# A hybrid S5 / sparse-attention layer step: projection loads reordered across two queues, output projection rewritten in three reduced-width terms

## The chip, the cores and the metric
The kernel runs on one core of one Trainium2 chip. The metric is the device time of one launch in microseconds (us). Three runs of the kernel before are known; the profile is of one further execution.

## What is computed
One inference step of one decoder layer for two groups of tokens that share the weights: a prompt of 1024 tokens and 8 sequences of 8 sampled tokens with a past of 4096. All data is float32.

```
z = rmsnorm(x, norm_mix_w) @ w_in            # split: S5 input u, q, six K/V parts, head gates, merge gates
q, k = rope(rmsnorm per head)                # per-head norm and rotary
A = up(glu(gelu(S5(u))));  B = up(gates * (compressed + selected + window attention))
x = x + (sigmoid(g_s5) * A + sigmoid(g_nsa) * B) @ w_out
x = x + square(relu(rmsnorm(x, norm_ffn_w) @ w_ffn1)) @ w_ffn2
```

Besides the new x, the step returns the new K/V rows, the window buffers and the S5 states. The window buffer of a sampled sequence is its old one moved up by 8 rows, with 8 new rows behind: most of it is a plain copy from one place in device memory to another.

## The kernel before, in words
`build` calls one function for each stage, and each stage is a block: all five engines end it before any starts the next. In order: `phase_project`, `phase_s5`, `phase_compress`, `phase_sampled`, `phase_prompt`, a product for the gated linear unit, `phase_merge`, `phase_out`, `phase_ffn1`, `phase_ffn2`. Inside a block the engines run their own instruction streams and meet only at semaphores (`then_inc`, `wait_ge`). SyncE (SP) and ScalarE (ACT) each feed a hardware DMA queue of their own; in the profile SP's is q1 and ACT's q10. An engine that issues a DMA can do nothing else until the issue is through.

**`phase_project`** treats nine tiles of 128 tokens (TT is 8 prompt tiles, tile 8 holds the 64 sampled tokens). For a tile, ACT squares and sums `xt` (L249) and takes the root (L251), DVE takes the reciprocal (L290) and scales to `xn` (L293), PE transposes eight times against `ident` (L369), DVE weighs with `mixw` into `hs` (L300), and PE multiplies by the 1304 columns of `w_qkv` (L375) in parts of 512, 512 and 280 columns over eight chunks of the inner dimension. ACT then empties the three results (L222 to L233) and DVE normalises and rotates the heads (`rotate`, with `normw` and `rope`). Two details order the start. PE's `body(t)` transposes tile t+1 ahead of the product of tile t, and tile 0's product goes chunk by chunk, each chunk waiting for its own weights (`w_ld[c]`). ACT's `body(t)` squares tile t+2 ahead of emptying tile t. The loads of this block:
- SP issues `xt0` (L166), `xt1` (L167) and then the eight chunks of `w_qkv` (L170), 652 KB each; later `xt` tiles wait for `xn_ready` (L175).
- ACT issues `mixw` (L203), three loads for `normw` (L205, L207), `rope` (L209), `ident` (L210), and the two copies of kept window rows from `state_k_win` and `state_v_win` to the outputs (L214), 2016 KB each. Only then does it reach its first square.
- DVE waits for all constants but `ident` ahead of its first `normalise`; PE waits for `ident` ahead of its first transpose.

**`phase_out`** treats the same nine tiles. SP loads `xt` (L2552) and, behind tile 0's, eight chunks of `w_out` (L2556), 512 KB each. GpSimd (POOL) copies a tile of `mergedT` into `mt` (L2566) when the product two tiles back is done, and issues the store of the tile behind it (L2572) after waiting for `x1_set`. PE multiplies: eight chunks by two halves of 512 columns, in plain float32 (L2597), then transposes the tile before (L2586). DVE adds the residual (L2637), ACT squares and takes the root (L2613, L2615), DVE scales (L2640, L2643) and weighs the transposed tile into `hT` (L2627).

`phase_merge` (L2447), `phase_ffn1` (L2718) and `phase_ffn2` (L2874) already use another way to multiply: an operand is split into a high part of type float32r (ScalarE's copy into that type) and a low part (VectorE's subtraction of the high part from the original), and three products high by high, high by low and low by high are accumulated (`TERMS`).

Of the kernel before, what the change touches and what calls it, by code (L numbers as in the profile page):

```python
# [6 lines left out]
F32 = mybir.dt.float32  # L7
I32 = mybir.dt.int32
F32R = mybir.dt.float32r
ALU = mybir.AluOpType  # L10
# [6 lines left out]
P = 128  # L17
# [103 lines left out]
def phase_project(nc, d, r):  # L121


    with ExitStack() as ctx:
# [38 lines left out]
        @block.sync  # L163
        def _(sp):
            x_p = d["x_prompt"].rearrange("a (t p) n -> (a t) p n", p=P)
            sp.dma_start(xt[0][:], x_p[0]).then_inc(x_ld[0], 16)  # L166
            sp.dma_start(xt[1][:], x_p[1]).then_inc(x_ld[1], 16)  # L167
            w = d["w_in"][0, :, OFF_Q:OFF_MIX].rearrange("(c p) n -> p c n", p=P)
            for c in range(DT):
                sp.dma_start(w_qkv[:, c, :], w[:, c, :]).then_inc(w_ld[c], 16)  # L170
            with sp.Fori(0, TT // 2 - 1) as i:
                for k in range(2):

                    sp.wait_ge(xn_ready, 2 * i + k + 1)
                    sp.dma_start(xt[k][:], x_p[ds(2 * i + k + 2, 1)].rearrange("t p n -> (t p) n")).then_inc(x_ld[k], 16)  # L175
            sp.wait_ge(xn_ready, TT - 1)
            sp.dma_start(xt[0][0:NS, :], d["x_sample"].rearrange("b t n -> (b t) n")).then_inc(x_ld[0], 16)
            sp.wait_ge(z_evac, 3 * NT)
            sp.wait_ge(k_copied, NT)
            n = 0  # L180
            flat = lambda name: d[name].rearrange("z a t h c -> (z a t) (h c)")
            for src, c, names in ((k_nat, 0, "k_cmp"), (v_nat, 0, "v_cmp"), (k_nat, 1, "k_slc"), (v_nat, 1, "v_slc")):
                sp.dma_start(flat(names + "_p").rearrange("(t p) c -> p t c", p=P), src[:, 0:TT, c, :]).then_inc(stored, 16)
                sp.dma_start(flat(names + "_s"), src[0:NS, TT, c, :]).then_inc(stored, 16)
                n += 2
            for src, names in ((k_nat, "k_win"), (v_nat, "v_win")):
                sp.dma_start(flat(names + "_p").rearrange("(t p) c -> p t c", p=P),
                             src[:, TT - WIN // P:TT, 2, :]).then_inc(stored, 16)
                new = d[names + "_s"].rearrange("z b w h c -> (z b) w (h c)")
                for b in range(NB):  # L190
                    sp.dma_start(new[b, WIN - TS:WIN, :], src[TS * b:TS * b + TS, TT, 2, :]).then_inc(stored, 16)
                    n += 1
                n += 1


            sp.dma_start(d["v_new"].rearrange("n (c w) -> n c w", c=2), v_nat[0:NS, TT, 1:3, :]).then_inc(stored, 16)
            sp.wait_ge(gates_ready, 1)
            sp.dma_start(d["g_new"], gates[0:NS, TT, :]).then_inc(stored, 16)
            sp.wait_ge(stored, 16 * (n + 2))

        @block.scalar
        def _(act):
            act.dma_start(mixw[:], d["norm_mix_w"].rearrange("z (c p) -> p (z c)", p=P),  # L203
                          allow_slow_non_contiguous=True).then_inc(c_ld[0], 16)
            act.dma_start(normw[:, 0:NH, :], d["normw_q"]).then_inc(c_ld[1], 16)  # L205
            for h in range(NKV):
                act.dma_start(normw[:, NH:HN, :].rearrange("p (b h) c -> p b h c", h=NKV)[:, :, h, :],  # L207
                              d["normw_k"]).then_inc(c_ld[4 + h], 16)
            act.dma_start(rope[:], d["rope"].rearrange("(t p) c f -> p t c f", p=P)).then_inc(c_ld[3], 16)  # L209
            act.dma_start(ident[:], d["identity"]).then_inc(c_ld[2], 16)  # L210

            for n, (state, out) in enumerate((("state_k_win", "k_win_s"), ("state_v_win", "v_win_s"))):
                keep = lambda ap, at: ap.rearrange("z b w h c -> (z b) w (h c)")[:, at:at + WIN - TS, :]
                act.dma_start(keep(d[out], 0), keep(d[state], TS)).then_inc(copied, 16)  # L214

            def evac(t, k):
                act.wait_ge(z_done, 3 * t + 1)
                if behind(t, 2):
# [46 lines left out]

            body(0, 0, 0)
            body(1, 1, 0)
            with act.Fori(1, TT // 2 - 1) as i:
                for k in range(2):
                    body(2 * i + k, k, i)  # L270
# [11 lines left out]
        def _(dve):  # L282
            link = Chain(dve, ch_v)
            dve.memset(eps[:], EPS).then_inc(eps_set, 1)
            for c in (0, 1, 3, 4, 5):
                dve.wait_ge(c_ld[c], 16)

            def normalise(t, k):
                dve.wait_ge(x_rms, t + 1)
# [36 lines left out]
                dve.sem_inc(rope_done, 1)  # L326

            normalise(0, 0)
            weigh(0, 0)
            normalise(1, 1)  # L330

# [6 lines left out]
                    rotate(t - 1, 1 - k)  # L338

            body(0, 0)  # L340
            body(1, 1)
            with dve.Fori(1, TT // 2 - 1) as i:
                for k in range(2):
# [2170 lines left out]
            turns(dve, body)  # L2514


def phase_out(nc, d, r, mergedT, h2T):

    with ExitStack() as ctx:
        sb = lambda name, shape: ctx.enter_context(nc.sbuf_tensor("o_" + name, shape, F32))  # L2520
        sem = ctx.enter_context(Semaphores(nc, "o_"))
        ident = r["ident"]
        w = sb("w", [P, DT, D])
        ffnw = sb("ffnw", [P, DT])
        xt = [sb(f"x{k}", [P, D]) for k in range(2)]
        x1 = [sb(f"x1{k}", [P, D]) for k in range(2)]
        xn = [sb(f"xn{k}", [P, D]) for k in range(2)]
        junk = sb("junk", [P, D])
        mt = [sb(f"mt{k}", [P, DT, P]) for k in range(2)]
        ssum, rms, rstd = sb("ssum", [P, 2]), sb("rms", [P, 2]), sb("rstd", [P, 2])  # L2530
        eps = sb("eps", [P, 1])
        z_ps = [ctx.enter_context(nc.psum_tensor(f"o_z{k}", [P, 2, 512], F32)) for k in range(2)]
        xT_ps = ctx.enter_context(nc.psum_tensor("o_xT", [P, DT, P], F32))
        w_ld = [sem(f"w_ld{c}") for c in range(DT)]
        x_ld = [sem("x_ld0"), sem("x_ld1")]
        (c_ld, mt_set, z_done, x1_set, squared, rooted, xn_set, xT_done, h2_set, eps_set, ch_v) = (
            sem(n) for n in ("c_ld", "mt_set", "z_done", "x1_set", "squared", "rooted", "xn_set", "xT_done", "h2_set", "eps_set", "ch_v"))
        x1_stored = [sem("x1_stored0"), sem("x1_stored1")]
# [21 lines left out]
        @block.gpsimd  # L2560
        def _(pool):
            def body(t, k):

                if behind(t, 2):
                    pool.wait_ge(z_done, t - 1)
                pool.tensor_copy(mt[k][:], mergedT[:, :, ds(t * P, P)]).then_inc(mt_set, 1)  # L2566
                if behind(t, 1):
                    store(t - 1, 1 - k)

            def store(t, k):  # L2570
                pool.wait_ge(x1_set, t + 1)
                pool.dma_start(tile(x1_d, t), x1[k][:]).then_inc(x1_stored[k], 16)  # L2572

            token_tiles(pool, body)
            store(TT, 0)
            pool.wait_ge(x1_stored[0], 16 * (TT // 2 + 1))
            pool.wait_ge(x1_stored[1], 16 * (TT // 2))

        @block.tensor
        def _(pe):  # L2580
            def transposes(t, k):
                pe.wait_ge(xn_set, t + 1)
                if behind(t, 1):
                    pe.wait_ge(h2_set, t)
                for c in range(DT):
                    ins = pe.transpose(xT_ps[:, c, :], xn[k][:, c * P:(c + 1) * P], ident[:])  # L2586
                ins.then_inc(xT_done, 1)

            def body(t, k):
                pe.wait_ge(mt_set, t + 1)  # L2590
                if behind(t, 2):
                    pe.wait_ge(x1_set, t - 1)
                for c in range(DT):
                    if isinstance(t, int) and t == 0:
                        pe.wait_ge(w_ld[c], 16)
                    for b in range(2):
                        ins = pe.matmul(z_ps[k][:, b, :], mt[k][:, c, :], w[:, c, b * 512:(b + 1) * 512],  # L2597
                                        start=(c == 0), stop=(c == DT - 1))
                ins.then_inc(z_done, 1)
                if behind(t, 1):  # L2600
                    transposes(t - 1, 1 - k)

            token_tiles(pe, body)
            transposes(TT, 0)

        @block.scalar
        def _(act):
            act.dma_start(ffnw[:], d["norm_ffn_w"].rearrange("z (c p) -> p (z c)", p=P), allow_slow_non_contiguous=True).then_inc(c_ld, 16)
            act.wait_ge(eps_set, 1)

            def body(t, k):
# [8 lines left out]
        def _(dve):  # L2620
            link = Chain(dve, ch_v)
            dve.memset(eps[:], EPS).then_inc(eps_set, 1)
            dve.wait_ge(c_ld, 16)

            def weigh(t, k):
# [363 lines left out]
def build(nc, d):  # L2989
# [5 lines left out]
    with ExitStack() as whole:  # L2995
# [3 lines left out]
        with ExitStack() as mixers:  # L2999
# [16 lines left out]
            with ExitStack() as sampled:  # L3016
                r["qbd"] = sb("qbd", [P, NB + 1, MR], sampled)
                r["g_rows"] = sb("g_rows", [MR, NB, 3], sampled)
                r["osum"] = sb("osum", [P, NB, DH], sampled)
                r["sel_bias"] = sb("sel_bias", [P, NB, 32], sampled)  # L3020
                phase_compress(nc, d, r, hT_at)
                phase_sampled(nc, d, r)
            r["oT"] = sb("oT", [P, NG, TPAD])
            phase_prompt(nc, d, r)
            yT2 = sb("yT2", [P, FT, TPAD])
# [3 lines left out]
                           tokens(yT2, ft, at, n), tokens(yT2, ft, at, n), 1.0, tokens(yT, ft, at, n), ALU.add, ALU.mult)))  # L3029
            r["yT"] = yT2  # L3030
            phase_merge(nc, d, r, mergedT, hT_at, yT_at)
            phase_out(nc, d, r, mergedT, hT)
        aT_at = nc.sbuf_base
        aT = whole.enter_context(nc.sbuf_tensor("aT", [P, KF, TOK], F32))
        phase_ffn1(nc, d, hT, aT, hT_at, aT_at)
# [34 lines left out]
```

## Time and profile before

| | us |
|---|---|
| runs of the kernel before | 2688.17, 2676.04, 2678.54 (median 2678.54) |
| the profiled execution, its time | 2676.09 |
| the profiled execution, its span (first to last instruction) | 2673.5 |
| PE busy within the span | 2387.7 (89%) |
| mean granted TensorE clock | 0.93 |

The span leaves out 2.6 us around the instructions. The work in the terms of the profile: PE and PEld are TensorE's products and its weight loads, which overlap them; DVE is VectorE, ACT ScalarE, POOL GpSimd, and a q behind an engine's name is its queue or sequencer. A float32 product appears as two MATMUL records with a LDWEIGHTS each, a float32r product as one. Mean durations of matmuls include the pipeline, so the distance from one start to the next says what one costs in a stream.

### The profile page before, as it was taken

What the parts mean: (1) busy time and instruction counts of PE and PEld (TensorE: products, weight loads), DVE (VectorE), ACT (ScalarE), POOL (GpSimd) and SP (SyncE); (2) the same over time, 40 slices, a digit from 0 to 9 for tenths busy, and PEclk for the clock granted to TensorE, in tenths of its full rate; (3) what the DMA queues carried; (4) which work ended last, traced back from release to release, by engine and by line L of the source; (5) the groups of instructions that cost most, each with busy time, mean ns of one, the idle gap of its engine ahead of it and who ended that gap; (6) DMA issues with size and microseconds to landing.
All of it is one profiled execution on the core that took longest, in us unless ns stands there. A gap on an engine that the chain in (4) does not pass through costs nothing. (4 is left out here: it accounts for less than half of the span.)

```text
span 2673.5 us, 44380 instructions
## 1 busy us (share of the span) xinstructions
PE 2387.7 (89%) x17738; PEld 2036.8 (76%) x17738; DVE 1159.6 (43%) x2119; ACT 787.5 (29%) x1505; POOL 212.6 (8%) x285
## 2 busy tenths in 40 slices
PE   4994975999977769999969999897999998999998
PEld 2552765999964458888838888643999998999998
DVE  1552783455534457777722111122222122555554
ACT  1121133344423334545420101011211112444442
POOL 0000231111011223110000000010000000000000
PEclk9997976999958978999979999998999999999999
DMA  5004211333224530000020111221211112112122
GB/s 193 28 0 148 48 29 68 114 138 128 80 115 186 226 117 1 1 1 1 1 63 24 48 47 24 79 79 59 73 39 47 43 43 90 41 48 74 42 79 75
DMA packets 133725, 183.22 MB, mean 69 GB/s; under 512 B 21952, under 2 KB 111745, under 8 KB 125089
## 3 DMA queue, kind: packets, MB, share of 16 engines
q1 hardware_dynamic: 114624, 91.09, 11.9%
q0 software_dynamic: 13664, 85.46, 8.4%
q10 hardware_dynamic: 5312, 4.96, 0.5%
q8 instruction: 85, 1.39, 0.2%
q14 instruction: 40, 0.32, 0.0%
HBM read 162.46 MB, written 23.16 MB: 69 GB/s over the span
## 5 line engine op out<-in xcount | busy, mean ns | idle before, releaser
L2941 DVE TENSOR_TENSOR f_a_lo<-aT,f_a_hi 128x1088 fp32r<-128x1088 f32 x128 | 164.2, 1290 | 100.4 <-ACT f_a_hi L2903 99.2
L1288 PE MATMUL c_h_ps<-c_xT_hi,c_w_hi 64*128 64x256 f32 (+1 forms) x1152 | 199.1, 312 | 0.9 <-ACT c_xb L1415 0.6
L1288 PE MATMUL c_h_ps<-c_xT_lo,c_w_hi 64*128 64x256 f32 (+1 forms) x1152 | 187.6, 292 | 0.0
L1288 PE MATMUL c_h_ps<-c_xT_hi,c_w_lo 64*128 64x256 f32 (+1 forms) x1152 | 187.5, 292 | 0.0
L2874 PE MATMUL f_ps<-f_a_hi,f_w_hi 128*128 128x384 f32 (+1 forms) x768 | 171.9, 332 | 11.0 <-DVE f_a_lo L2941 11.0
L2718 PE MATMUL e_ps<-e_h_hi,e_w_hi 128*128 128x384 f32 (+1 forms) x768 | 170.0, 329 | 11.6 <-DVE e_h_lo L2765 11.6
L2903 ACT ACTIVATE f_a_hi<-aT 128x1088 fp32r<-128x1088 f32 x128 | 141.8, 1112 | 120.3 <-PE f_ps L2874 120.1
L2874 PE MATMUL f_ps<-f_a_lo,f_w_hi 128*128 128x384 f32 (+1 forms) x768 | 170.1, 329 | 0.0
L2874 PE MATMUL f_ps<-f_a_hi,f_w_lo 128*128 128x384 f32 (+1 forms) x768 | 170.1, 329 | 0.0
L2718 PE MATMUL e_ps<-e_h_hi,e_w_lo 128*128 128x384 f32 (+1 forms) x768 | 169.7, 329 | 0.0
L2718 PE MATMUL e_ps<-e_h_lo,e_w_hi 128*128 128x384 f32 (+1 forms) x768 | 169.7, 329 | 0.0
L2755 DVE TENSOR_TENSOR e_w_lo<-aT,e_w_hi 128x1024 fp32r<-128x1024 f32 x32 | 39.2, 1225 | 294.8 <-ACT e_w_hi L2728 294.8
L375 PE MATMUL z_ps<-w_qkv,hs 128*128 128x512 f32 (+1 forms) x432 | 161.2, 533 | 0.0
L2287 ACT ACTIVATE pr_prob<-pr_s_ps,pr_nmax 128x63 f32<-128x63 f32 (+6 forms) x192 | 109.6, 571 | 159.9 <-DVE pr_nmax L2326 158.0
L1517 DVE TENSOR_TENSOR c_xT_lo<-c_t_ps,c_xT_hi 128x512 fp32r<-128x512 f32 (+1 forms) x144 | 93.0, 647 | 142.1 <-ACT c_xT_hi L1408 138.8
L2447 PE MATMUL m_ps<-m_h_hi,m_w_hi 128*128 128x384 f32 (+1 forms) x384 | 134.7, 351 | 18.9 <-DVE m_h_lo L2496 18.9
L2227 PE MATMUL pr_o_ps<-kept,pr_pT 128*128 128x64 f32 x1056 | 148.0, 286 | 1.2 <-DVE pr_pT L2264 0.5
L1288 PEld LDWEIGHTS c_h_ps<-c_xT_hi,c_w_hi 64*128 64x128 f32 x1152 | 138.8, 201 | 10.2 <-issue 5.3
L2227 PEld LDWEIGHTS pr_o_ps<-kept,pr_pT 128*128 128x128 f32 x1056 | 137.7, 202 | 5.0 <-DVE pr_pT L2264 2.5
L2718 PEld LDWEIGHTS e_ps<-e_h_hi,e_w_hi 128*128 128x128 f32 x768 | 131.8, 188 | 11.9 <-issue 11.9
L375 PEld LDWEIGHTS z_ps<-w_qkv,hs 128*128 128x128 f32 x432 | 82.4, 192 | 75.9 <-issue 70.0
L2874 PEld LDWEIGHTS f_ps<-f_a_hi,f_w_hi 128*128 128x128 f32 x768 | 131.5, 189 | 11.3 <-issue 11.3
(469 smaller groups left out, 4860.4 us busy)
## 6 DMA issues: line engine op xcount, KB each, us to landing
aT<-in_w_ffn SPq DMA_DIRECT2D x32, 512.0 KB, 4.0
f_w<-in_w_ffn SPq DMA_DIRECT2D x32, 512.0 KB, 3.5
m_w_g<-in_w_in SPq DMA_DIRECT2D x16, 512.0 KB, 5.2
w_qkv<-in_w_in SPq DMA_DIRECT2D x8, 652.0 KB, 19.8
scratch_x<-o_x POOLq DMA_DIRECT2D x9, 512.0 KB, 4.9
hT<-scratch_x POOLq DMA_DIRECT2D x4, 1152.0 KB, 7.1
scratch_hT_kept<-hT SPq DMA_DIRECT2D x1, 4352.0 KB, 19.5
hT<-scratch_hT_kept SPq DMA_DIRECT2D x1, 4352.0 KB, 14.9
```

What stands on the lines that cost most here:

```text
L375: multiply = lambda b, c: pe.matmul(z_ps[:, b, 0:parts[b][1]], hs[k][:, c, :], w_qkv[:, c, parts[b][0]:sum(parts[b])], start=(c == 0), sto ...
L1288: ins = pe.matmul(h_ps[:, h, 0:n], w1_parts[wp][rows, v, 2 * c + l + CS * half, :], xT[c % RING][xp][rows, l * n + half:l * n + half + n], ...
L1517: dve.tensor_tensor(columns(xT[c % RING][1], b), transposed(b, c), columns(xT[c % RING][0].bitcast(F32), b), ALU.subtract).then_inc(x_low, 1)
L2227: ins = pe.matmul(o_ps[:, g, br, :], pT[u % 2][:, m, :], v_nat[:, t, br, own(g)], start=(m == 0), stop=(m == len(tiles) - 1))
L2287: act.activation(prob[u % AHEAD][:, 0:s.shape[1]], s, ACT.Exp, bias=nmax[:, u:u + 1], accum_out=sums[:, u:u + 1]).then_inc(exp_done, 1)
L2447: pe.matmul(ps[n % 2][:, g, 0:m], w_split[k][g][wp][:, t, :], h[hp][:, t, at:at + m], start=(t == 0 and e == 0), stop=(t == DT - 1 and e = ...
L2718: ins = pe.matmul(ps[k][:, b, 0:cols], w[k][wp][:, c, :], h[hp][:, c, at:at + cols], start=(c == 0 and m == 0), stop=(c == DT - 1 and m == 2))
L2755: dve.tensor_tensor(w[k][1][:], raw[k], w[k][0][:].bitcast(F32), ALU.subtract).then_inc(w_split, 1)
L2874: ins = pe.matmul(ps[f][:, b, 0:cols], w[m % 2][wp][:, k, f * P:(f + 1) * P], a[n % AB][ap][:, at:at + cols], start=(n == 0 and e == 0), s ...
L2903: copy = lambda out, in_: act.activation(out, in_, ACT.Copy)
L2941: dve.tensor_tensor(a_lo[n % AB][:], aT[:, KC * c + k, :], a_hi[n % AB][:].bitcast(F32), ALU.subtract).then_inc(a_split, 1)
```

## The change
Two stages are changed. In `phase_project`, SP issues `ident` behind `xt0`, and the `normw` and `rope` loads behind `xt1`, all ahead of `w_qkv`; ACT keeps only `mixw`. The two copies of kept rows are issued by ACT behind its bodies of tiles 0 and 1. DVE waits for `mixw` only ahead of its first `weigh`, and for `normw` and `rope` behind `body(0)`. In `phase_out` both operands are split, ACT and DVE split the weights chunk by chunk, POOL splits each tile of `mergedT`, and PE makes three products for each one before.

```diff
 phase_project, SP
             sp.dma_start(xt[0][:], x_p[0]).then_inc(x_ld[0], 16)
+            sp.dma_start(ident[:], d["identity"]).then_inc(c_ld[2], 16)
             sp.dma_start(xt[1][:], x_p[1]).then_inc(x_ld[1], 16)
+            sp.dma_start(normw[:, 0:NH, :], d["normw_q"]).then_inc(c_ld[1], 16)
+            for h in range(NKV):
+                sp.dma_start(normw[:, NH:HN, :].rearrange("p (b h) c -> p b h c", h=NKV)[:, :, h, :],
+                              d["normw_k"]).then_inc(c_ld[4 + h], 16)
+            sp.dma_start(rope[:], d["rope"].rearrange("(t p) c f -> p t c f", p=P)).then_inc(c_ld[3], 16)
 phase_project, ACT
-            (the same normw, rope and ident loads, and the two copies of kept rows)
             body(0, 0, 0)
             body(1, 1, 0)
+            for state, out in (("state_k_win", "k_win_s"), ("state_v_win", "v_win_s")):
+                ...
+                act.dma_start(keep(d[out], 0), keep(d[state], TS)).then_inc(copied, 16)
 phase_project, DVE
-            for c in (0, 1, 3, 4, 5):
-                dve.wait_ge(c_ld[c], 16)
             normalise(0, 0)
+            dve.wait_ge(c_ld[0], 16)
             weigh(0, 0)
 ...
             body(0, 0)
+            for c in (1, 3, 4, 5):
+                dve.wait_ge(c_ld[c], 16)
             body(1, 1)
 phase_out
+        over = lambda name, shape, at: nc.alloc_sbuf_tensor_at("o_" + name, shape, F32R, offset=at)
+        w_lo_at = nc.sbuf_base
         w = sb("w", [P, DT, D])
+        w_split = [over("w_hi", [P, DT, D], w_at), over("w_lo", [P, DT, D], w_lo_at)]
-        mt = [sb(f"mt{k}", [P, DT, P]) for k in range(2)]
+        mt = [[...(f"o_mt_hi{k}", [P, DT, P], F32R)), over(f"mt_lo{k}", [P, DT, P], mt_at + k * DT * P * 4)]
+              for k in range(2)]
 phase_out, POOL
-                pool.tensor_copy(mt[k][:], mergedT[:, :, ds(t * P, P)]).then_inc(mt_set, 1)
+                pool.tensor_copy(mt[k][0][:], mergedT[:, :, ds(t * P, P)]).then_inc(mt_high, 1)
+                pool.wait_ge(mt_high, t + 1)
+                pool.nop(nofuse=True)
+                pool.tensor_tensor(mt[k][1][:], mergedT[:, :, ds(t * P, P)], mt[k][0][:].bitcast(F32), ALU.subtract).then_inc(mt_set, 1)
 phase_out, PE
                     if isinstance(t, int) and t == 0:
-                        pe.wait_ge(w_ld[c], 16)
-                    for b in range(2):
-                        ins = pe.matmul(z_ps[k][:, b, :], mt[k][:, c, :], w[:, c, b * 512:(b + 1) * 512],
-                                        start=(c == 0), stop=(c == DT - 1))
+                        pe.wait_ge(w_low, c + 1)
+                    for m, (mp, wp) in enumerate(((0, 0), (0, 1), (1, 0))):
+                        for b in range(2):
+                            ins = pe.matmul(z_ps[k][:, b, :], mt[k][mp][:, c, :], w_split[wp][:, c, b * 512:(b + 1) * 512],
+                                            start=(c == 0 and m == 0), stop=(c == DT - 1 and m == 2))
 phase_out, ACT
+            for c in range(DT):
+                act.wait_ge(w_ld[c], 16)
+                act.activation(w_split[0][:, c, :], w[:, c, :], ACT.Copy).then_inc(w_high, 1)
 phase_out, DVE
+            for c in range(DT):
+                dve.wait_ge(w_high, c + 1)
+                dve.tensor_tensor(w_split[1][:, c, :], w[:, c, :], w_split[0][:, c, :].bitcast(F32), ALU.subtract).then_inc(w_low, 1)
```

The high part of the weights lies where `oT` (the attention output) was, the low part of `mt` where the old `yT` was; both are dead by then. The low part of the weights overwrites the loaded weights in place.

## Rows read from the trace of the kernel before

**Rows 1.** The page's busy times, shares of the span and instructions of each engine.
```profile
PE 2387.7 (89%) x17738; PEld 2036.8 (76%) x17738; DVE 1159.6 (43%) x2119; ACT 787.5 (29%) x1505; POOL 212.6 (8%) x285
```

**Rows 2.** Timeline of the first 45 us: start, duration, engine, what, [idle before].
```profile
2.12 11.18 ACTq L207 DMA_DIRECT2D normw<-in_k_norm_w  x2
13.32 4.56 ACTq L209 DMA_DIRECT2D rope<-in_rope  x1
17.91 11.19 ACTq L210 DMA_DIRECT2D ident<-in_identity  x1
...
31.23 1.28 ACT L249 ACT_TABLE_LOAD   x1 [31.23 <-issue]
...
43.18 2.77 PE L375 MATMUL z_ps<-w_qkv,hs 128*128 128x512 f32 x3
```

**Rows 3.** Weight issues (ns, starts); then first tile, ident, first and last chunk: KB, us to landing.
```profile
L170 SPq DMA_DIRECT2D w_qkv<-in_w_in x8: 432/1080/8068, 1.9 to 19.1; - x8
...
xt<-in_x_prompt SPq DMA_DIRECT2D x1, 512.0 KB, 3.7
ident<-in_identity ACTq DMA_DIRECT2D x1, 64.0 KB, 16.3
w_qkv<-in_w_in SPq DMA_DIRECT2D x1, 652.0 KB, 19.2
w_qkv<-in_w_in SPq DMA_DIRECT2D x1, 652.0 KB, 14.1
```

**Rows 4.** PE's weight loads while the first product speeds up and where it ends.
```profile
46.59 1.07 PEld L375 LDWEIGHTS z_ps<-w_qkv,hs 128*128 128x128 f32 x3 [0.52 <-issue]
47.90 0.19 PEld L375 LDWEIGHTS z_ps<-w_qkv,hs 128*128 128x128 f32 x1 [0.24 <-issue]
...
62.55 1.03 PEld L369 LDWEIGHTS xT_ps<-ident,xn 128*128 128x128 f32 x8
```

**Rows 5.** Stretches: PE, PEld, DVE, ACT, POOL busy, clock, DMA share, GB/s.
```profile
24.00:27.00 3.00, 0.00 (x0) 0.00 (x0) 0.00 (x0) 0.00 (x0) 0.00 (x0) 1.00 0.94 341
...
1719.80:1723.30 3.50, 3.42 (x4) 1.51 (x5) 0.00 (x0) 0.00 (x0) 0.00 (x0) 0.50 1.03 419
...
1900.00:2180.00 280.00, 280.00 (x1682) 280.00 (x1681) 58.24 (x48) 53.12 (x93) 1.59 (x3) 1.00 0.17 49
```

**Rows 6.** ACT's square of the third tile, which waited for its load.
```profile
52.45 1.06 ACT L249 ACTIVATE sq_junk<-xt 128x1024 f32<-128x1024 f32 x1 [15.80 <-DMA xt<-in_x_prompt]
```

**Rows 7.** The output projection's product: line view, then timeline of two tiles.
```profile
L2597 PE MATMUL o_z<-o_w,o_mt 128*128 128x512 f32 x288 | 126.7, 599 | 9.7 <-DMA o_w<-in_w_out 9.7
...
1750.02 13.90 PE L2597 MATMUL o_z<-o_w,o_mt 128*128 128x512 f32 x32
1763.75 1.04 PE L2586 MATMUL o_xT<-ident,o_xn 128*128 128x128 f32 x8
1764.62 0.59 PE L2597 MATMUL o_z<-o_w,o_mt 128*128 128x512 f32 x1
```

**Rows 8.** The FFN's float32r products: starts in a stream of 384 columns.
```profile
1961.40 0.66 PE L2718 MATMUL e_ps<-e_h_hi,e_w_lo 128*128 128x384 f32 x3
1961.90 0.66 PE L2718 MATMUL e_ps<-e_h_hi,e_w_hi 128*128 128x384 f32 x3
```

**Rows 9.** Residual add in the output projection, first start, last start, and the waits.
```profile
1735.67 1.22 DVE L2637 SCALAR_TENSOR_TENSOR o_x<-o_z,o_x 128x1024 f32<-128x1024 f32 x1 [21.93 <-PE o_z L2597]
...
L2637 DVE SCALAR_TENSOR_TENSOR o_x<-o_z,o_x x9: 1224/1225/1225, 1735.7 to 1851.6; 128x1024 f32<-128x1024 f32 x9
```

**Rows 10.** Splitting work elsewhere: ACT copy, DVE subtraction, POOL copy, POOL subtraction.
```profile
L2728 ACT ACTIVATE e_w_hi<-aT 128x1024 fp32r<-128x1024 f32 x3 | 3.2, 1054 | 16.0 <-DMA aT<-in_w_ffn 16.0
L2755 DVE TENSOR_TENSOR e_w_lo<-aT,e_w_hi 128x1024 fp32r<-128x1024 f32 x3 | 3.7, 1223 | 17.9 <-ACT e_w_hi L2728 17.9
...
L2566 POOL COPY o_mt<-kept 128x1024 f32 x6 | 6.3, 1049 | 0.0
...
L2169 POOL TENSOR_TENSOR pr_qs<-kept,pr_qs 64x1024 fp32r<-64x1024 f32 x6 | 14.1, 2354 | 0.5
```

More of the change, by code:

```diff
@@ L204, in _ @@
                           allow_slow_non_contiguous=True).then_inc(c_ld[0], 16)
[L205 to L214, printed above, removed]
             def evac(t, k):
@@ L267, in _ @@
             body(1, 1, 0)
+            for state, out in (("state_k_win", "k_win_s"), ("state_v_win", "v_win_s")):
+                keep = lambda ap, at: ap.rearrange("z b w h c -> (z b) w (h c)")[:, at:at + WIN - TS, :]
+                act.dma_start(keep(d[out], 0), keep(d[state], TS)).then_inc(copied, 16)
             with act.Fori(1, TT // 2 - 1) as i:
@@ L2514, in _, with phase_out @@
             turns(dve, body)
-def phase_out(nc, d, r, mergedT, h2T):
+def phase_out(nc, d, r, mergedT, h2T, w_at, mt_at):
     with ExitStack() as ctx:
@@ L2522, in phase_out @@
         ident = r["ident"]
+        over = lambda name, shape, at: nc.alloc_sbuf_tensor_at("o_" + name, shape, F32R, offset=at)
+        assert DT * D <= (NG + FT) * TPAD and 2 * DT * P <= FT * TPAD
+        w_lo_at = nc.sbuf_base
         w = sb("w", [P, DT, D])
+        w_split = [over("w_hi", [P, DT, D], w_at), over("w_lo", [P, DT, D], w_lo_at)]
         ffnw = sb("ffnw", [P, DT])
@@ L2528, in phase_out @@
         junk = sb("junk", [P, D])
-        mt = [sb(f"mt{k}", [P, DT, P]) for k in range(2)]
+        mt = [[ctx.enter_context(nc.sbuf_tensor(f"o_mt_hi{k}", [P, DT, P], F32R)), over(f"mt_lo{k}", [P, DT, P], mt_at + k * DT * P * 4)]
+              for k in range(2)]
         ssum, rms, rstd = sb("ssum", [P, 2]), sb("rms", [P, 2]), sb("rstd", [P, 2])
@@ L2535, in phase_out @@
         x_ld = [sem("x_ld0"), sem("x_ld1")]
+        w_high, w_low, mt_high = sem("w_high"), sem("w_low"), sem("mt_high")
         (c_ld, mt_set, z_done, x1_set, squared, rooted, xn_set, xT_done, h2_set, eps_set, ch_v) = (
@@ L3022, in build @@
                 phase_sampled(nc, d, r)
+            oT_at = nc.sbuf_base
             r["oT"] = sb("oT", [P, NG, TPAD])
@@ L3031, in build @@
             phase_merge(nc, d, r, mergedT, hT_at, yT_at)
-            phase_out(nc, d, r, mergedT, hT)
+            phase_out(nc, d, r, mergedT, hT, oT_at, yT_at)
         aT_at = nc.sbuf_base
```

## The prediction

> **What bounds the kernel now.** The page's first part comes first: PE is busy 89% of the span, no other engine half of it [rows 1]. So the kernel goes by PE, and a change pays where it takes away PE work or a stretch in which PE has none. Both stages of the change are such places. The timeline of the start shows the idle one: PE's first product starts at 43.18. Behind it stands ACT, which is issuing DMAs until 31.23 and squares nothing before; its issues of `normw` and `ident` take 11.18 and 11.19 us, long past what writing a descriptor list should need, so they wait for room in the queue [rows 2]. The DMA view says that ACT's issue is not the only late thing: the first weight chunk, issued at 1.9, lands at 1.9 + 19.2 = 21.1, the last at 19.1 + 14.1 = 33.2, and `ident` at 17.91 + 16.3 = 34.2 [rows 2, 3]. Three gates stand within 3 us of each other, and opening one alone would give little.
>
> From 43.18 PE is continuously busy. Its weight loads have gaps of 0.52 us up to 46.59 and 0.24 from 47.90, the spacing of records at 1.2 and then 2.4 GHz, and the first product ends at 62.55: 19.4 us [rows 2, 4]. The following stages come behind PE-bound tiles, so what the start gains passes to the end.
>
> **Part 1, the start.** Removed from ACT are six issues and two copies, 1.49 to 31.2. What is left from ACT's first table load to PE's first product is 43.18 - 31.23 = 11.95 us, two squares, two scalings and 16 transposes in turn [rows 2]. `xt0` lands at 1.0 + 3.7 = 4.7 [rows 3], so the product could start at 16.65. `ident` (64 KB) and `xt1` are right behind `xt0` on SP and hide under this chain; so does `mixw`, whose place is as before.
>
> The weights decide whether it does start then. SP is now moved past five more issues with 64 + 256 + 2 x 96 + 288 = 800 KB in small pieces, and all of it is ahead of 8 x 652 KB. The total to be moved before the last chunk, 1024 + 800 + 5216 KB = 7.2 MB, is the same as before, which landed by 34.2: 7.2 MB in 31 us is 231 GB/s. The quickest stretch of that start moved 341 GB/s [rows 5], at which the last chunk would land at 3 + 21 = 24; at the old average it lands at 34. The first chunk has 1.8 MB ahead of it and lands between 3 + 2.5/0.341 = 10 and its old 21.1, or 25 if SP's small pieces cost it their full share. I take 20, close to the old row, because that chunk landed late with only 1 MB ahead of it in its own queue. Then the product runs 20 to 39.4, chunk by chunk at 2.4 us, and the last chunk has until about 37 to land, which both bounds allow. Gain: 62.55 - 39.4 = **23 us**; bounds are 26.5 (start at 16.65) and 18 (first chunk at 25).
>
> What is late next is `xt2`. SP issues it behind the last weight chunk, and ACT squares it ahead of emptying tile 0, PE transposes it ahead of tile 1's product. Before it landed at 52.45, beside the two copies, against a product that ended at 62.55 [rows 4, 6]. Now it should land within 2 us of the last weight chunk, 26 to 36, plus some 3 us for square, root and scaling: at 39 at worst, the moment PE wants it. I book nothing, and 0 to 4 us as a bound. The copies, 4 MB, move to about 60 us, where ACT's issues (about 2 us of work if the queue is empty, 12 if not) stand between tiles that take PE about 20 us; they are waited for only at the block's end some 150 us later. DVE's later waits for `normw` and `rope` are for data ahead of the weights: nothing.
>
> The rule that speaks against this part: the Trainium skill (DMA: Bandwidth & Descriptors, "Rules for kernel authors") holds that spreading DMAs over issuing engines doesn't raise bandwidth, since all run on the same 16 DMA engines, and saves only issue time, "usually small relative to the DMA itself". By it, moving issues from ACT to SP would give the start nearly nothing. The row has 31.2 us of issue time on ACT [rows 2], so I side with the row, and keep the rule as a rival.
>
> **Part 2, the output projection.** A float32 product of 512 columns is two records; 288 stand for 144 products. A tile's 32 records take 13.73 us (1750.02 to 1763.75), 429 ns each; the 8 transposes behind add 0.87 [rows 7]. So a tile takes 14.60, and 8 of them are 116.8; the first to the last residual add, 1735.67 to 1851.6, are 115.9 [rows 9]. Now a tile is 8 x 3 x 2 = 48 products of one record. The FFN's stream has three of 384 columns each 0.50 us, 167 ns each [rows 8], or 434 ps a column; 512 columns by that are 222 ns, and half of the float32 pair's 429 is 215 for the same columns. I take 216, nearest the row of equal width. 48 x 216 = 10.37 us, plus 0.87, is 11.24 a tile against 14.60: 3.36 x 8 = **27 us** for the tiles behind the first. At 222 ns it is 3.07 x 8 = 24.6. At worst three records cost 1.5 times a pair's share, no gain at all; no float32r row is near that.
>
> The first tile: PE starts 1719.8 in before, when the first chunk lands. Now ACT's copy (1.05) and DVE's subtraction (1.22) are ahead of it [rows 10], and it starts 2.5 later, at 1722.3. Both pass chunks at 1.05 to 1.23 us, quicker than PE's 6 x 216 = 1.30, so PE isn't starved once under way. The 3.5 us at the granted clock 0.50 [rows 5] halve the work done, before and after: 10.4 + 1.75 = 12.1, so the first residual add is at 1734.5 against 1735.67: 1 us gained, bounds 3 lost and 2 gained. After the last tile the chain of add, square, root, scaling and transposes stays.
>
> POOL: the copy is 1.05. The subtraction isn't in the trace in this size; the nearest is 2354 ns, 1024 elements on 64 partitions [rows 10]. I take 2.4, and as bounds 1.05 (a plain copy) and 4.7 (twice). Per tile POOL waits for x1_set, issues a store (0.5), copies and subtracts: 1.2 + 0.5 + 1.05 + 2.4, about 5.5 us behind a product's end, and PE wants the result 11.2 behind it. Hidden, up to a subtraction of about 8 us. The first two tiles are done by 1721, while PE waits for weights. DVE and ACT have about 5 us of work in 11.2: hidden.
> The Trainium skill (SBUF — State Buffer, the shared port rule) says that VectorE and GpSimd lock each other out of a shared port for whole instructions. No run here yet shows it for this subtraction; by it POOL's part could wait some 1.2 us for a DVE instruction, which leaves the sum as it is.
>
> **Sum.** 23 + 27 + 1 = 51 us off the profiled execution's span of 2673.5: 2622.5, or 2625.1 with the 2.6 around it. The median is 2.5 over the profiled time, so 2627.6, about **2628 us**, a gain of 1.9%. A measurement of this kernel can tell some 0.5%, 13 us, from no change.
>
> **Rivals.**
> *A. Weights keep PE waiting.* SP's small pieces go in front of the weights; if the first chunk lands at 30, between the old first one's 21.1 and the old last one's 33.2 [rows 3], the product runs 30 to 49.4 or later and the start gains 10 to 13. For it: the queue was evidently full in before. Against: less traffic beside it, as the copies are gone. Time: 2628 + 12 = 2640. 15%.
> *B. Issue time isn't the gate.* Landing times stay as they were, with weights at 33 and a slow array in between, and the start gains at most 3: 2648. It is what the cited rule gives. Against: three of the four things that were late change their place in the queue. 5%.
> *C. POOL sets the output tile's pace.* A subtraction of T over 8 us makes the tile 11.2 + (T - 8); at 11.4 us the output gain is gone: 2655. Against: POOL's row of 2.35. 4%. A start as forecast with a float32r stream of 240 ns is a milder form, 2637, 3%.
> *D. Slower than before.* The output projection at the low clock throughout: 48 products at 427 ns are 20.5 us against 13.7, times 9 is 61 us lost there, against 23 won at the start: 2678.5 + 61 - 23, near 2717. Each tile at 1.2 GHz costs 20.5 - 10.4 = 10.1 of the 51 won, so the sign turns with the sixth such tile, and the seventh makes it measurable. Against: the same three-term stream ran 280 us at 1.00 in the FFN [rows 5]. 3%.
> The change not doing what it says is B together with C, 2675; 1%.
>
> **Chances.** Forecast 69%, A 15%, B 5%, C 7% in both forms, D 3%, none 1%. Its own range is 2618 (start at the floor, weights keeping up, +4) to 2637 (first chunk at 25, `xt2` late, 222 ns). The range that holds 8 in 10 takes in most of A and is 2614 to 2643. Faster by over 0.5% (below 2665): all but D and the last, 95%; within: 2%; slower: 3%.
>
> **What would show it.** Start: ACT's first square near 6 us instead of 32.5; PE's first product at 17 to 25 and its end near 39; no wait of PE for DVE behind it over 4 us; ACT's copies near 60. Output: 432 products of about 216 ns, a distance of 11.2 us between residual adds, POOL's subtraction near 2.4 us, and the stage's first product near 1722 plus the shift. The prediction is wrong if PE's first product still ends past 50, or if those adds are over 12 apart.

## The result and the profile after

The changed kernel took 2647.6 us (median of 4 runs, 2638.2 to 2649.8) against 2680.4 (4 runs) before: a ratio of 0.9865 with a 95% interval of 0.9836 to 0.9894. It is faster, by 36 us (28 to 44), and 5 us outside the range, whose centre was 2628. Its profiled execution has a span of 2645.6, 27.9 less than the first one of before.

The busy times of the page, which answer to [rows 1]:

```profile
PE 2379.7 (90%) x17882; PEld 2079.5 (79%) x17882; DVE 1171.3 (44%) x2127; ACT 796.6 (30%) x1513; POOL 235.9 (9%) x294
```

PE has 144 records more and is busy 8 us less, which is the output projection: 432 records in place of 288, each cheaper.

**The start.** The timeline of the changed kernel, in lines that answer to [rows 2]: start, duration, engine, what, [idle before].

```profile
2.87 1.77 SPq L171 DMA_DIRECT2D normw<-in_k_norm_w  x2
4.68 0.59 SPq L173 DMA_DIRECT2D rope<-in_rope  x1
5.04 1.28 ACT L244 ACT_TABLE_LOAD   x1 [5.04 <-DMA xt<-in_x_prompt]
5.32 17.66 SPq L176 DMA_DIRECT2D w_qkv<-in_w_in  x8
...
15.20 1.97 PE L368 MATMUL xT_ps<-ident,xn 128*128 128x128 f32 x8 [3.04 <-DVE xn L289]
...
23.03 19.37 PE L374 MATMUL z_ps<-w_qkv,hs 128*128 128x512 f32 x48 [5.87 <-DMA w_qkv<-in_w_in]
...
35.44 1.06 ACT L244 ACTIVATE sq_junk<-xt 128x1024 f32<-128x1024 f32 x1 [24.99 <-DMA xt<-in_x_prompt]
...
42.01 1.03 PEld L368 LDWEIGHTS xT_ps<-ident,xn 128*128 128x128 f32 x8
```

ACT is free at once and waits for its tile alone. PE could have started its first product at 17.2, waits 5.87 us for the first weight chunk and starts at 23.03. The view of the issues has that chunk's KB and us to landing, and for the eight weight issues the shortest, median and longest in ns:

```profile
w_qkv<-in_w_in SPq DMA_DIRECT2D x1, 652.0 KB, 17.6
...
L176 SPq DMA_DIRECT2D w_qkv<-in_w_in x8: 432/468/13772, 5.3 to 22.5; - x8
```

Issued at 5.32, it landed at 22.9. SP, which was through with the small loads by 5.3, then stood 13.8 us in one of the weight issues. The product ended at 42.0 where it had ended at 62.55 [rows 4]: 20.5 us gained. The third tile was squared at 35.4 and scaled by 37.9, four microseconds ahead of PE's need.

**The output projection.** Timeline of PE at the first tile (low clock, then full) and the residual adds of DVE:

```profile
1715.21 1.19 PE L2606 MATMUL o_z<-o_w_hi,o_mt_hi 128*128 128x512 f32 x2 [12.27 <-DVE o_w_lo L2637]
1716.19 1.05 PE L2606 MATMUL o_z<-o_w_lo,o_mt_hi 128*128 128x512 f32 x2
...
1722.26 0.63 PE L2606 MATMUL o_z<-o_w_hi,o_mt_lo 128*128 128x512 f32 x2
1722.73 0.63 PE L2606 MATMUL o_z<-o_w_hi,o_mt_hi 128*128 128x512 f32 x2
1723.20 0.63 PE L2606 MATMUL o_z<-o_w_lo,o_mt_hi 128*128 128x512 f32 x2
...
1728.57 1.23 DVE L2652 SCALAR_TENSOR_TENSOR o_x<-o_z,o_x 128x1024 f32<-128x1024 f32 x1 [4.56 <-PE o_z L2606]
1739.67 1.23 DVE L2652 SCALAR_TENSOR_TENSOR o_x<-o_z,o_x 128x1024 f32<-128x1024 f32 x1 [4.74 <-PE o_z L2606]
1751.88 1.23 DVE L2652 SCALAR_TENSOR_TENSOR o_x<-o_z,o_x 128x1024 f32<-128x1024 f32 x1 [6.63 <-PE o_z L2606]
```

Two products start every 0.465 us, so one costs 232 ns. The whole stream and what it left for the others stand in the views by line:

```profile
L2652 DVE SCALAR_TENSOR_TENSOR o_x<-o_z,o_x x9: 1224/1225/1225, 1728.6 to 1823.9; 128x1024 f32<-128x1024 f32 x9
...
L2574 POOL TENSOR_TENSOR o_mt_lo<-kept,o_mt_hi 128x1024 fp32r<-128x1024 f32 x7 | 18.3, 2620 | 1.1 <-POOL o_mt_hi L2571 1.1
```

The first to the last add took 95.3 us against 115.9 [rows 9]. POOL's subtraction is 2.6 us and holds up nobody. From PE's last product of the merge to its first of the FFN it was 1710.2 to 1870.4 before, and is 1702.9 to 1842.7 now: 160.2 against 139.8, 20.4 us gained.

**Where the rest went.** 20.5 + 20.4 = 41, but the two spans differ by 27.9. The unchanged stages between the projection and the gated linear unit have the missing time: 1097 us before, 1110 now. Most of it is the attention over the prompt. Its stretches, before and after, with the columns of [rows 5]:

```profile
991.40:1341.00 349.60, 326.95 (x2320) 293.39 (x2320) 266.75 (x744) 169.01 (x515) 43.94 (x37) 0.92 0.03 11
...
968.30:1333.50 365.20, 345.46 (x2320) 310.80 (x2320) 266.87 (x744) 169.69 (x515) 43.89 (x37) 0.86 0.03 11
```

Count of instructions, DVE's and POOL's busy time are the same; PE's granted clock is 0.86 instead of 0.92 and the stretch is 15.6 us longer. PE is idle for 20 to 23 us of this stage, in many short waits, and its clock is at 1.2 GHz for parts of it: 56 us before and 99 us in the changed kernel. The expectations below call this the low-clock time.

### The profile page after: what moved, and what is told of

Same layout as the page of the kernel before. It is cut to its first block and busy times, and to the rows that moved or that the text cites. A ratio compares the mean times of both kernels' runs of the same rounds, so it can differ in the third digit from the quotient of the medians.

```text
span 2645.6 us, 44711 instructions
## 1 busy us (share of the span) xinstructions
PE 2379.7 (90%) x17882; PEld 2079.5 (79%) x17882; DVE 1171.3 (44%) x2127; ACT 796.6 (30%) x1513; POOL 235.9 (9%) x294
## 5 line engine op out<-in xcount | busy, mean ns | idle before, releaser
L2226 PE MATMUL pr_o_ps<-kept,pr_pT 128*128 128x64 f32 x1056 | 155.6, 296 | 1.1 <-DVE pr_pT L2263 1.0
L2226 PEld LDWEIGHTS pr_o_ps<-kept,pr_pT 128*128 128x128 f32 x1056 | 145.8, 212 | 5.0 <-DVE pr_pT L2263 2.4
```

Of the source, the lines that this page charges most:

```text
L2226: ins = pe.matmul(o_ps[:, g, br, :], pT[u % 2][:, m, :], v_nat[:, t, br, own(g)], start=(m == 0), stop=(m == len(tiles) - 1))
```

## The experiments

Each kernel's stages were measured by PE's first and last instruction in each.

**One part at a time, and both kernels again.** Four kernels on one chip, with 16 runs of the kernel before, median 2685.5 us.

```diff
 e1_output_only: the changed kernel, with
-phase_project of the changed kernel
+phase_project of the kernel before
 e2_start_only: the kernel before, with
-phase_project of the kernel before
+phase_project of the changed kernel
 e3_change_again, e4_before_again: nothing edited
```

Output projection alone: 

> Only the output projection is changed, the start is as before. Theory M (the two parts add up, and what is missing from the sum of 51 us is 7 us in the output stage plus low-clock time that comes by chance in the prompt attention): the output stage is 20 to 21 us shorter than before, the attention stage has its old spread, the whole gains 20 +- 6 us. Rival N (the new code slows another stage by itself): the gain is under 12 us and the low-clock time of the attention stage is near 99 us as in the changed kernel, though the start is untouched.

Start alone: 

> Only the projection's start is changed. Theory M: PE's first product near 23.0 instead of 43.2, the block's product chain ends 20.5 us earlier, and the whole gains 20.5 us less whatever the clock costs in the attention stage of this execution (low-clock time there between 50 and 100 us, 349 to 365 us long). Rival P (an earlier start shifts the later stages so that the attention stage always gets more low-clock time, and the gain of the start is given back there): the attention stage is 365 us long again and the whole gains only 5 to 8 us.

The changed kernel again: 

> The changed kernel again, for a second profile and an interval. If the 99 us of low clock in the attention stage belong to this kernel (rival P), they are there again within a few us and the stage is 365 us long; if they come by chance (theory M), this profile shows another figure, between 50 and 100 us, and the stage's length follows it at half a us per us of low clock.

The kernel before again: 

> The kernel before again, for a second profile. Theory M: low-clock time in the attention stage differs from the first profile's 56 us by several us and its length from 349.6 with it. Rival P: 56 us and 349.6 us again, within 2 us.

| kernel | ratio to before, 95% interval | gain, us | attention stage, us | clock in it |
|---|---|---|---|---|
| output projection alone | 0.9911 (0.9883 to 0.9939) | 24 | 349.6 | 0.92 |
| start alone | 0.9947 (0.9927 to 0.9967) | 14 | 359.1 | 0.89 |
| change again | 0.9844 (0.9813 to 0.9876) | 42 | 361.2 | 0.88 |
| before again | one run | | 359.2 | 0.89 |
| before, first profile | | | 349.6 | 0.92 |
| change, first profile | | | 365.2 | 0.86 |

The stage of the kernel before, in its second profile:

```profile
990.10:1349.30 359.20, 335.32 (x2320) 300.63 (x2320) 266.90 (x744) 169.14 (x515) 43.90 (x37) 0.89 0.03 11
```

The same kernel has 349.6 in one execution and 359.2 in another, at clocks of 0.92 and 0.89. So a difference of 10 us in this stage can't be put down to a change; rival N falls, since the output projection alone had its shortest form, and the strict form of rival P falls too, as the start alone had 359.1, which the kernel before has as well. The two parts add up: 24 + 14 = 38, near 42 and, by the stages of the first two profiles, 41. The start alone is the odd one: its next block starts 20.3 us earlier than in the first profile of before, its timed gain is 14 (9 to 20).

**The small constants behind the weights.** In `e5_constants_last` the `normw` and `rope` loads go behind the eight chunks on SP.

```diff
             sp.dma_start(xt[1][:], x_p[1]).then_inc(x_ld[1], 16)
-            (the three normw loads and the rope load)
             for c in range(DT):
                 sp.dma_start(w_qkv[:, c, :], w[:, c, :]).then_inc(w_ld[c], 16)
+            (the three normw loads and the rope load)
```

> Both parts of the change, with the normw and rope loads issued behind the eight weight chunks instead of ahead of them. Theory W (the first weight chunk came at 22.9 because some 736 KB in small pieces were ahead of it in SP's queue): the chunk lands by 17, PE's first product starts at 16.7 to 18 instead of 23.0, and the first product ends near 36.5, 5 to 6 us earlier; against the kernel before the whole gains about 47 instead of 41 us. Rival S (the order in the queue is all the same, the same total has to pass and the slowest of the 16 engines sets each landing): PE's first product starts at 22 to 23 again.

PE's timeline of that kernel, and the first chunk's landing:

```profile
16.70 19.47 PE L374 MATMUL z_ps<-w_qkv,hs 128*128 128x512 f32 x48
36.84 1.09 PE L368 MATMUL xT_ps<-ident,xn 128*128 128x128 f32 x8 [0.67 <-DVE xn L289]
...
w_qkv<-in_w_in SPq DMA_DIRECT2D x1, 652.0 KB, 7.0
```

The chunk, issued at 2.40, landed at 9.4, and PE started at 16.70, as soon as ACT, DVE and the transposes let it. The forecast's floor of 16.65 was right, and what held the changed kernel at 23.0 was the 736 KB in small pieces ahead of the weights. The time is not spread evenly over them. Here is what SP's queue moved in the changed kernel from 5.5 to 16.8 us, when no other queue had anything to move, and from 16.8 to 20.8:

```profile
DMA packets 1128, 0.54 MB, mean 48 GB/s; under 512 B 1061, under 2 KB 1061, under 8 KB 1128
q1 hardware_dynamic: 1128, 0.54, 15.3%
...
DMA packets 1988, 0.62 MB, mean 155 GB/s; under 512 B 1963, under 2 KB 1963, under 8 KB 1988
```

The small pieces are of 256 bytes, so the 256 KB of the `normw` load for q are 1024 of them, and they come first. About so many took 11.3 us, with the DMA engines busy for 15% of the time; the 1920 pieces of the other small loads took 4. So most of what the small loads cost is one of them. The kernel builds it with a step of 0 over partitions and heads: all 1024 pieces read the same 256 bytes of device memory. Whether that is the reason, no run tests.

In `e5_constants_last` the third tile is late: its load is behind the constants' slow issues, and PE waits 0.67 us for it. The ratio was 0.9813 (0.976 to 0.9867), a gain of 50 us with a wide interval. It was run again as `e12_constants_last_again`, without an edit.

> The changed kernel with the small constants behind the weights, again, for an interval. By stage lengths it is 41 + 5.3 = 46 us quicker than before and 5 quicker than the changed kernel: a ratio of 0.983 to the kernel before. Rival: the order of the constants moves nothing that lasts, and the ratio is the changed kernel's 0.9844 or more.

It gave 0.9834 (0.981 to 0.9859), 44.5 us, a median of 2640.5, and a stage length of 352.1 in the attention. Both theories' numbers lie in the interval, so that it beats the changed kernel as a whole is not shown by timing beyond doubt; that its projection ends at 198.1 and 197.7 instead of 203.4 is.

**The copies of kept rows.** `e7_copies_first` puts the two copies back ahead of ACT's first square, `e8_only_copies_moved` is the kernel before with those copies moved behind two tiles and nothing else.

```diff
 e7_copies_first, ACT, against the changed kernel
             act.dma_start(mixw[:], ...)
+            (the two copies of kept rows)
 ...
             body(1, 1, 0)
-            (the two copies of kept rows)
 e8_only_copies_moved, ACT, against the kernel before
             act.dma_start(ident[:], d["identity"]).then_inc(c_ld[2], 16)
-            (the two copies of kept rows)
 ...
             body(1, 1, 0)
+            (the two copies of kept rows)
```

> The changed kernel with the two copies of kept rows issued by ACT right behind mixw, ahead of its first square, as before the change; the constants stay with SP. Theory C (what was taken off ACT matters through the constants' issues, and the copies alone take ACT some 2 to 4 us): ACT's first square waits for its tile at about 6 to 7 us as in the changed kernel, but the 4 MB beside the weights make the first chunk land later, at 28 to 35, and PE's first product ends by 8 to 14 us later. Rival N (the copies' traffic is hidden): the first product within 1 us of 23.0.

> The kernel before with only the two copies of kept rows issued later, behind the bodies of tiles 0 and 1; the constants stay with ACT. Theory Q (the constants' issues hold ACT until 29.1, and ident lands at 34): ACT's first square at 30.5 instead of 32.5, PE's first product at 41 to 42 instead of 43.2, so 2 us of the 20 gained. Rival T (the copies' traffic was what made the constants late): a first product before 35.

The queue's timeline in `e7_copies_first`, and PE's:

```profile
3.07 20.90 SPq L171 DMA_DIRECT2D normw<-in_k_norm_w  x2
24.02 2.51 SPq L173 DMA_DIRECT2D rope<-in_rope  x1
26.57 8.11 SPq L176 DMA_DIRECT2D w_qkv<-in_w_in  x8
...
29.24 1.97 PE L368 MATMUL xT_ps<-ident,xn 128*128 128x128 f32 x8 [17.13 <-DVE xn L289]
35.01 15.25 PE L374 MATMUL z_ps<-w_qkv,hs 128*128 128x512 f32 x35 [3.79 <-DMA w_qkv<-in_w_in]
```

Theory C holds: ACT's copies cost it 2 us of issue, but the first product starts at 35.0, 12 us late. Two things are late behind the copies. The second tile, issued at 1.93 and ahead of all small loads, is squared only at 26.73. And SP's issue of the two `normw` loads of 96 KB takes 20.90 us instead of 1.77, so that the weights are issued at 26.57. What the queues moved from 8 to 13 us, first with the copies, then in the changed kernel without them:

```profile
DMA packets 159, 1.06 MB, mean 212 GB/s; under 512 B 129, under 2 KB 129, under 8 KB 144
q10 hardware_dynamic: 15, 0.97, 45.3%
q1 hardware_dynamic: 144, 0.09, 5.5%
...
DMA packets 343, 0.09 MB, mean 18 GB/s; under 512 B 343, under 2 KB 343, under 8 KB 343
q1 hardware_dynamic: 343, 0.09, 6.4%
```

With the copies, 15 pieces of some 65 KB went on ACT's queue, and on SP's 15 rows of the second tile (4 KB) and 129 small pieces. The Trainium skill (DMA: Bandwidth & Descriptors, "Queues, rings and completion order") says that each DMA engine goes round-robin between its queues a packet at a time. For the rows of the tile the trace agrees, 15 to 15, which fits a tile of 512 KB that takes 25 us; the 129 small pieces are no one-to-one turn with the 15 large ones. Nor are the copies what makes small pieces slow. Without them, and with nothing in ACT's queue, 343 went in the same 5 us, 18 GB/s with the engines busy for 6.4% of the time. So the small pieces crawl by themselves, and the copies make them 2.7 times slower. The short issue of 1.77 us in the changed kernel is no sign of a quick load either: there it is the weight issue behind it that takes 13.8 us.

In `e8_only_copies_moved` theory Q holds:

```profile
17.93 10.59 ACTq L210 DMA_DIRECT2D ident<-in_identity  x1
28.61 1.28 ACT L246 ACT_TABLE_LOAD   x1 [28.61 <-issue]
...
41.40 8.81 PE L375 MATMUL z_ps<-w_qkv,hs 128*128 128x512 f32 x19
```

Moving the copies alone gains 1.8 us against the first profile of the kernel before, and 0.6 us against its third, whose first product starts at 42.0. With the constants on SP and the copies first the gain was 8 us. The start's 20 us need both: ACT free of the constants, and no copies beside SP's loads.

**What a float32r product costs.** `e6_quarters` cuts each product of 512 columns into two.

```diff
                         for b in range(2):
-                            ins = pe.matmul(z_ps[k][:, b, :], mt[k][mp][:, c, :], w_split[wp][:, c, b * 512:(b + 1) * 512],
-                                            start=(c == 0 and m == 0), stop=(c == DT - 1 and m == 2))
+                            for e in range(2):
+                                at = b * 512 + e * 256
+                                ins = pe.matmul(z_ps[k][:, b, e * 256:(e + 1) * 256], mt[k][mp][:, c, :], w_split[wp][:, c, at:at + 256],
+                                                start=(c == 0 and m == 0 and e == 0), stop=(c == DT - 1 and m == 2 and e == 1))
```

> The changed kernel with each float32r product of 512 columns of the output projection cut into two of 256. A product of 512 took 232 ns, of 384 176, of 320 151. Theory F (each product costs its columns at 2.4 GHz and about 17 ns besides): 256 columns take about 124 ns, a tile of 96 products 11.9 plus 0.87, so 12.8 us from one residual add to the next instead of 12.0. Rival R (the array takes about 0.453 ns for each column of such a product): 116 ns and 12.0 us. Rival L (the weight load of 188 ns comes through): over 150 ns and over 15 us.

The median distance of two starts at full clock was 118 ns, between the 116 of rival R and the 124 of theory F and much nearer the first, and the adds ran from 1730.4 to 1828.0, 12.2 us a tile against 11.9:

```profile
L2654 DVE SCALAR_TENSOR_TENSOR o_x<-o_z,o_x x9: 1223/1225/1225, 1730.4 to 1828.0; 128x1024 f32<-128x1024 f32 x9
```

Rival R holds: 118, 151, 176 and 232 ns for 256, 320, 384 and 512 columns are 0.461, 0.472, 0.458 and 0.453 ns a column, nearly one rate: two products of 256 cost 4 ns more than one of 512, where theory F had 17. Theories F and L fall. A plain float32 record of 512 columns needs 429 ns [rows 7], and half of it is 0.42 ns a column. A float32r column costs some 8% more than that half, and three terms cost 3 x 232 / (2 x 429) = 0.81 of a float32 product, not 0.75.

**Chance or position?** Three more profiles and one more timing, of kernels already described, without an edit.

> The kernel with only the start changed, again. Its first measurement gained 14 us (interval 9 to 20) where the stages' lengths say 20.5. Theory M (the low-clock time of the attention stage is a matter of chance in each execution, with the same mean for both starts): over two measurements the gain is within 16 to 24 us. Rival P' (an early start brings more low clock on the average, some 6 us of time): it is again 10 to 16.

> The kernel before, a third profile, for the spread of the attention stage: so far 56 and 76 us of low clock and 349.6 and 359.2 us long. Theory M: somewhere in 50 to 100 and 349 to 366. Rival P': again at most 76.

> The kernel with only the start changed, a further profile for the spread of the attention stage: so far 76 us of low clock and 359.1 us. Theory M: anywhere in 50 to 100 us, a value under 70 among the further profiles. Rival P': 76 or more.

The start alone measured 0.9941 (0.9914 to 0.9968), 16 us (9 to 23). The attention stage in these three:

```profile
974.80:1329.00 354.20, 331.53 (x2320) 297.70 (x2320) 267.89 (x744) 169.62 (x515) 43.99 (x37) 0.90 0.03 11
...
993.50:1343.40 349.90, 327.26 (x2320) 293.35 (x2320) 266.83 (x744) 169.26 (x515) 43.99 (x37) 0.92 0.03 11
...
977.80:1328.90 351.10, 327.48 (x2320) 293.88 (x2320) 267.38 (x744) 169.29 (x515) 43.94 (x37) 0.92 0.03 11
```

The start alone had 359.1, 354.2 and 351.1: the stage's length changes from execution to execution of one kernel, by up to 8 us here and 9.6 in the kernel before, and rival P' fails for this stage, as it asked for no less low clock than the 76 us of the first profile and the last has 58. But on the timings theory M fails: it gave 16 to 24 us for the two measurements together, but their mean is 15, and the second, 16, is inside the 10 to 16 of P'.

Part of the gap is in what they were held against. The 20.4 us came from one profile of the kernel before, and that one had the slowest start: its S5 stage begins at 249.8, where the other two have 248.5 and 248.7. The start alone has 229.5, 230.4 and 230.1. The mean gain outside is 19.0 us, and both intervals hold that.

The rest would be in the unchanged code. The two later profiles of the start alone have 345.5 and 345.4 us in the compression stage, where the three of the kernel before have 340.0 to 340.2. From the first product behind the projection to the first of the gated linear unit, all unchanged code, the kernel before took 1097, 1107 and 1101 us, the start alone 1107, 1105 and 1105, the changed kernel 1110 and 1113. Yet `e8_only_copies_moved`, whose start is late, took 1111, and `e12_constants_last_again`, whose start is the earliest, 1096. Whether an earlier start brings some 5 us more of low clock on the average, or chance made these sets differ, isn't settled: single profiles scatter by more than the difference. An idle of 20 us put in behind the projection would ask this; it was not run.

## Why the prediction missed

**What bounds the kernel** was read rightly: PE, and at the start the issuing ACT, with weights and `ident` close behind. That removing the ACT gate alone would leave the others is shown by `e7_copies_first`: ACT is free at 5.0, but the second tile and the weights are late, and the start gains 8 us. `e8_only_copies_moved` doesn't test it, as it takes only 2 us of issue off ACT. ACT lost five issues and the two copies, not the six that the prediction counts; nothing hangs on it.

**Part 1**, 23 us forecast, 20.5 measured. The floor of 16.65, the product's length of 19.4 and the order of gates held. The first chunk was put at 20 and landed at 22.9, within the bounds. The reason given for 20, that it had been late before with only 1 MB ahead of it, was a poor guide. In the kernel before, it was late because of what ACT's queue moved beside it, and by a changing amount: it landed at 21.1, 15.2 and 15.9 in the three profiles, and at 9.4 in `e5_constants_last`, where ACT's queue has only `mixw`. In the changed kernel it was late because of the small pieces ahead of it in its own queue, the `normw` load for q above all, which the same run puts behind it. That 20 came near 22.9 is in part luck: the sum priced those pieces by their bytes, between 341 GB/s and the old average of 231, and they moved at 18 GB/s for most of their time. The 2.5 us between 23 and 20.5 come from there. The third tile wasn't late; the copies at 60.8 held up nothing; rival A, with the chunk at 30, did not come about. The prediction also weighed a rule of the Trainium skill (DMA: Bandwidth & Descriptors, "Issuing engines are not separate DMA queues"), that issuing DMAs from several engines saves only issue time, "usually small relative to the DMA itself". It sided with the row of 31.2 us, and that came out: with the issues off ACT, PE's first product went from 43.2 to 23.0.

**Part 2**, 28 us forecast, 20.4 measured. **This is the step that failed**, by the largest single amount: the price of a float32r product of 512 columns, taken as 216 ns, with 222 as the upper bound. It is 232. The two rows that gave the bound [rows 8] were the quickest stretch of that stream, 0.50 us for three. The stream as a whole said more: 1682 products in 280 us [rows 5] are 166.5 ns for a mean of 363 columns, 0.459 ns a column, and 512 of those are 235. The float32 pair's half as "the row of equal width" was the wrong neighbour: it has 0.419 ns a column, the float32r stream 0.453 or more. At 232 a tile is 48 x 0.232 + 0.87 = 12.0 us, and 2.6 instead of 3.36 saved on each of eight tiles is 6 us of the 7.6 missing. The first tile makes up most of the rest: from the merge's last product to the first add it was 25.5 us before and 25.7 after, where 1 us had been booked as gained. POOL was hidden as said, its subtraction 2.34 to 2.67 us where 2.4 was taken (whether waits for VectorE are in the longer ones, no run tells); rival C is out in its strong form, and its milder form, a stream of 240 ns, is about what happened. Rival D did not: the output stage ran at a clock of 0.97.

**The level** the forecast stood on was low. 2678.5 was the median of three runs; sets of 16 and 17 runs gave 2685.5 and 2682.9, and the executions of this kernel scatter by 10 us with the low clock in the middle stages. 2678.5 - 51 was 2628; 2685.5 - 41 is 2644.5, and the change measured 2647.6 and, again, 2643.6. Of the 20 us between 2628 and 2647.6, 7.6 are the output projection, 2.5 the first chunk, 4 to 7 the level, and the rest, some 2 to 6, lies in the middle stages and isn't attributed. The range held only the bounds of the two parts and no term for the clock in stages that the change doesn't touch: with every bound at its worst (18 - 4 at the start, 24.6 - 3 in the output projection) they give 2643, and the kernel was still 5 us above. With all at their best (26.5, 27 and 2) they give 2623; the 2618 of the prediction can't be added up from them.

## What to carry to other kernels

Price a stream of matmuls by its whole length over its count, at the same type, never by the best few rows or by another type at the same width. Small-piece loads go behind the large ones that gate the first product: here the order in one queue was worth 6 us at the first product, and copies in the other queue 12. Price such a load from a row of its own kind, not by its bytes: 256 KB in pieces of 256 bytes took 11 us with nothing beside them. When an issue takes long, look at what is already in its queue, as the wait falls on whichever issue comes next. Where a stage that waits often sits between two clock levels, two profiles of the same kernel come before any difference of spans under 15 us is explained.

## What was not expected of the hardware

- One kernel's attention stage took 349.6 or 359.2 us at a clock of 0.92 or 0.89, and over all profiles up to 365.4 at 0.86, with the same instructions.
- A float32r product cost 0.453 to 0.472 ns a column from 256 to 512 columns, half a float32 record 0.42.
- Some thousand pieces of 256 bytes, all from the same place, took 11.3 us of a queue with nothing beside them; the 1920 pieces behind them took 4.
- An issue of two loads of 96 KB took 1.77 us on SP in the changed kernel, where the next issue then took 13.8, 11.2 on ACT in the kernel before, and 20.90 on SP beside the copies.
- The same 652 KB chunk, issued within 3.5 us of the same moment, landed at 9.4 or 22.9 by what was ahead of it, and between 15.2 and 21.1 in three executions of the kernel before.
